# Mod weight loads moved from the GpSimd queue to ScalarE's, and DVE's mod sums placed behind its weight splits

## The diff under test

1. All loads of `mod2` chunks are issued from ScalarE's queue, 1 to 10 at the head of iteration j, 11 after the last iteration; GpSimd issues none. Their landing is counted on the semaphores of the slots like every other chunk.
2. DVE's `mod_sum` of `mod2` 5 to 10 comes behind `prepare(("up", j))` instead of ahead of it (for 4 it did already).
3. DVE's `mod_sum("mod1", 5)` comes behind `prepare(("in1", 6))` instead of ahead of it.

```diff
--- before.py
+++ after.py
@@ -339,7 +339,7 @@
             kdup_ready mask_ready as_half as_full nm_ready sink_arg sink_exp at_full at_kept_a at_kept_d
             r_ready pv_full pv_free row_ready aff_exp router_in router_w aff_ready rank_ready sel_ready wsel_full
             wsel_ready xe_full xe_low xe_high gate_full up_full silu_done hm_ready hmt_full hmt_ready y_ready sc_full x_added
-            f_ready stored decay_exp stage2_in mod_summed mod_landed0 mod_landed1 mod_landed2""".split()
+            f_ready stored decay_exp stage2_in mod_summed""".split()
         S = {n: es.enter_context(nc.semaphore(n)) for n in names}
         FREED = {"A": S["freed_a"], "D": S["freed_d"]}
 
@@ -451,29 +451,13 @@
         split = [n for n, name in enumerate(chunk_at)
                  if name[0] in ("in1", "in2", "m1", "m2", "up", "down", "out1", "out2")]
 
-        def on_gpsimd_queue(name):
-
-            return name[0] == "mod2" and name[1] >= 1
-
-        def on_scalar_queue(name):
-
-            return name[0] == "mod1" and name[1] >= 5 or name == ("mod2", 0)
-
-        def queued_parts(n):
-
-            return 0 if on_gpsimd_queue(order[n]) else len(chunks[n])
-
         def landed(eng, name):
 
             if name in early:
                 eng.wait_ge(S[f"landed{early[name][0]}"], 16)
                 return early[name][0]
             n = chunk_at[name]
-            if on_gpsimd_queue(name):
-                loads = sum(on_gpsimd_queue(order[m]) for m in range(n % RAW, n + 1, RAW))
-                eng.wait_ge(S[f"mod_landed{n % RAW}"], 16 * loads)
-                return n % RAW
-            loads = sum(queued_parts(m) for m in range(n % RAW, n + 1, RAW))
+            loads = sum(len(chunks[m]) for m in range(n % RAW, n + 1, RAW))
             eng.wait_ge(S[f"landed{n % RAW}"], 16 * loads)
             return n % RAW
 
@@ -519,6 +503,10 @@
         def summed_mods(tag, c):
 
             return c - PE_MODS + 1 + (12 - PE_MODS if tag == "mod2" else 0)
+
+        def on_scalar_queue(name):
+
+            return name[0] == "mod1" and name[1] >= 5 or name[0] == "mod2"
 
         def wait_spent(sp, n):
 
@@ -695,7 +683,7 @@
 
             early_load("x")
             for n in range(NCH):
-                if on_scalar_queue(order[n]) or on_gpsimd_queue(order[n]):
+                if on_scalar_queue(order[n]):
                     continue
                 if n >= RAW:
                     wait_spent(sp, n - RAW)
@@ -1266,7 +1254,7 @@
             def expert_chunk(it, m, rows):
 
                 sl = m % ESLOTS
-                loads = sum(queued_parts(n) for n in range(sl, NCH, RAW)) if sl < RAW else int(sl < SLOTS)
+                loads = sum(len(chunks[n]) for n in range(sl, NCH, RAW)) if sl < RAW else int(sl < SLOTS)
                 pe.wait_ge(S[f"landed{m % ESLOTS}"],
                            16 * (loads + it * (PAIR_CHUNKS // ESLOTS) + m // ESLOTS + 1))
                 return eslots[m % ESLOTS][:, :].rearrange("p (r n) -> p r n", r=rows)
@@ -1687,6 +1675,8 @@
                 A(act_high(k), act[:, k, :], ACT.Copy).then_inc(S["act_high"], 1)
 
             for j in range(UPN):
+                if j:
+                    mod_load("mod2", j)
                 for n in range(4):
 
                     f = 2 * j + n % 2 + (FT if n >= 2 else 0)
@@ -1705,7 +1695,7 @@
                 if j == UPN - 2:
                     for k in range(4):
                         round_act(k)
-            wait_full(act_e, ("up", UPN - 1, 3))
+            mod_load("mod2", 11)
             for j in range(6):
                 for k in range(4 * j + 4, min(4 * j + 8, FT)):
                     round_act(k)
@@ -2220,8 +2210,8 @@
             ve.tensor_tensor(f_tok[:, 0, :], f_sums[:, 0, :], f_sums[:, 1, :], ALU.add)
             ve.tensor_tensor(f_tok[:, 1, :], f_sums[:, 0, :], f_sums[:, 1, :], ALU.subtract).then_inc(
                 S["f_ready"], 1)
+            prepare(("in1", 6))
             mod_sum("mod1", 5)
-            prepare(("in1", 6))
             mod_columns("mod1", 4)
             mod_columns("mod1", 5)
             for g in range(FG):
@@ -2254,10 +2244,8 @@
                         conv[:, n, 0:L - 1], t[:, 1:L], cols[:, 2, f:f + 1], conv[:, n, 0:L - 1],
                         ALU.mult, ALU.add))
                     if n == 0:
-                        if j > PE_MODS:
-                            mod_sum("mod2", j)
                         prepare(("up", j))
-                        if j == PE_MODS:
+                        if j >= PE_MODS:
                             mod_sum("mod2", j)
                     if (j, n) == (UPN - 1, 1):
                         act_rest(0)
@@ -2626,10 +2614,6 @@
 
             add_parts("m1")
             sum_squares(2)
-            for c in range(1, 12):
-                n = chunk_at["mod2", c]
-                wait_spent(po, n - RAW)
-                po.dma_start(slot(n % RAW, KT), chunks[n][0]).then_inc(S[f"mod_landed{n % RAW}"], 16)
             po.wait_ge(S["mod_summed"], summed_mods("mod2", 11))
             po.dma_start(sc_pad[:, :, 0:NE], w_router_2[0].rearrange("(k p) e -> p k e", p=P)).then_inc(
                 S["router_in"], 16)
```

## The computation

```python
# end of first_block
h2 = modulate(rms_norm(x, norm2_w), sh2, sc2)
x = x + g2 * conv_ffn(h2, w_up, conv_w, conv_b, w_down)   # FFN_DIM = 2816
...
def conv_ffn(h, w_up, conv_w, conv_b, w_down):
    u = depthwise_conv3(h @ w_up, conv_w, conv_b)
    a, val = jnp.split(u, 2, axis=-1)
    return (jax.nn.gelu(a) * val) @ w_down
...
# start of second_block
mod = jax.nn.silu(c) @ w_ada[l] + b_ada[l]                 # w_ada: 1024 x 6144
sh1, sc1, g1, sh2, sc2, g2 = jnp.split(mod[:, None, :], 6, axis=-1)
...
x = x + g2 * expert_choice_ffn(h2, w_router[l], w_gate[l], w_up[l], w_down[l])   # 16 experts
```

## Baseline

| | |
|---|---|
| time, median of 3 runs | 2496.7 us (2493.79 to 2498.93) |
| profiled execution: its time, its span | 2498.93 us, 2496.7 us |
| TensorE busy | 2324.9 us (93%) |
| DVE busy | 897.7 us (36%) |
| ScalarE busy | 621.6 us (25%) |
| GpSimd busy | 146.5 us (6%) |
| chain that ended last, by engine | PE 73%, DMA 19%, DVE 4%, ACT 2% |
| 682 to 800 us of the span: TensorE, DVE, ScalarE busy | 117.73, 94.14, 44.52 us of 118.00 |

### One profiled run, no edit

The page is one execution under the profiler, slowest core; times in us unless marked ns, Lnnn a source line. Parts: engine busy times, 40 slices in busy tenths (PEclk is TensorE's granted clock), DMA queues, the critical chain, the costliest instruction groups (busy, mean ns, idle before and its releaser), DMA issues.

```text
span 2496.7 us, 25781 instructions
## 1 busy us (share of the span) xinstructions
PE 2324.9 (93%) x11168; PEld 1520.2 (61%) x11168; DVE 897.7 (36%) x1178; ACT 621.6 (25%) x876; POOL 146.5 (6%) x140
## 2 busy tenths in 40 slices
PE   6999999999999999998999997988998889898988
PEld 4874878877888878786677885434343434242434
DVE  4937445455688334545632433010000000010102
ACT  5314333243334235415533221000000000000001
POOL 0221000110000011210000020000000000000000
PEclk8999999999999999999999998999999999999998
DMA  7220444344554331210012235999999999999994
GB/s 269 101 79 1 151 160 142 122 149 169 187 183 171 136 135 68 82 65 32 1 35 101 72 131 239 423 428 428 428 427 428 427 428 427 428 427 428 428 428 171
DMA packets 111190, 570.10 MB, mean 228 GB/s; under 512 B 5390, under 2 KB 28215, under 8 KB 86503
## 3 DMA queue, kind: packets, MB, share of 16 engines
q1 hardware_dynamic: 95200, 523.57, 51.9%
q0 software_dynamic: 7152, 27.99, 3.2%
q10 hardware_dynamic: 8727, 16.91, 1.9%
HBM read 566.35 MB, written 2.10 MB: 228 GB/s over the span
## 4 chain that ended last, share of the span: by engine, by line
PE 73%; DMA 19%; DVE 4%; ACT 2%; issue 1%; ACTq 0%; SPq 0%; POOL 0%; DVEq 0%; POOLq 0%
PE ps L772 42%; DMA arena<-in_w_exp_up 9%; PE ps L1301 8%; PE ps L1364 6%; DMA arena<-in_w_exp_gate 6%; PE ps L1284 3%; DMA weights<-in_w_exp_gate 2%; PE ps L1187 1%; PE ps L1205 1%; DMA arena<-in_w_exp_down 1%; PE ps L1145 1%; DMA weights<-in_w_up 1%; PE ps L1011 1%; PE ps L1316 1%; PE ps L1164 1%
## 5 line engine op out<-in xcount | busy, mean ns | idle before, releaser
L772 PE MATMUL ps<-weights_r 128*128 128x512 f32 (+1 forms) x2784 | 860.2, 389 | 12.1 <-DVE hT_r L1929 4.0
L772 PEld LDWEIGHTS ps<-weights_r 128*128 128x128 f32 x2784 | 521.0, 189 | 125.2 <-issue 18.7
L772 PE MATMUL ps<-hT_r,weights_r 128*128 128x512 f32 x1264 | 462.6, 390 | 0.0
L1301 PE MATMUL ps<-weights,arena 128*64 128x512 f32 x768 | 355.2, 620 | 61.0 <-DMA weights<-in_w_exp_up 47.7
L1303 PE MATMUL ps<-weights,arena 128*64 128x512 f32 x768 | 355.9, 621 | 0.0
L1301 PEld LDWEIGHTS ps<-weights,arena 128*64 128x64 f32 x768 | 106.2, 142 | 290.6 <-issue 288.6
L1910 DVE TENSOR_TENSOR weights_r<-weights,weights_r 128x4096 fp32r<-128x4096 f32 (+1 forms) x46 | 197.1, 4284 | 209.2 <-ACT weights_r L1447 207.4
L772 PEld LDWEIGHTS ps<-hT_r,weights_r 128*128 128x128 f32 x1264 | 238.3, 188 | 51.0 <-issue 2.2
L772 PE MATMUL ps<-arena_r,weights_r 128*128 128x512 f32 (+1 forms) x640 | 225.1, 388 | 0.0
L1447 ACT ACTIVATE weights_r<-weights 128x4096 fp32r<-128x4096 f32 (+1 forms) x46 | 161.6, 3514 | 214.8 <-PE ps L772 118.9
L2521 DVE TENSOR_TENSOR hT<-hT,ps 128x512 f32<-128x512 f32 x32 | 22.0, 688 | 461.8 <-PE ps L1303 461.8
(11 more groups left out here) (294 smaller groups left out, 2531.6 us busy)
## 6 DMA issues: line engine op xcount, KB each, us to landing
weights<-in_w_exp_gate SPq DMA_DIRECT2D x48, 2048.0 KB, 23.1
weights<-in_w_exp_up SPq DMA_DIRECT2D x48, 2048.0 KB, 27.0
weights<-in_w_exp_down SPq DMA_DIRECT2D x48, 2048.0 KB, 27.1
weights<-in_w_in SPq DMA_DIRECT2D x18, 2048.0 KB, 8.3
arena<-in_w_exp_gate SPq DMA_DIRECT2D x16, 2048.0 KB, 27.1
arena<-in_w_exp_up SPq DMA_DIRECT2D x16, 2048.0 KB, 28.3
arena<-in_w_exp_down SPq DMA_DIRECT2D x16, 2048.0 KB, 28.5
weights<-in_w_up SPq DMA_DIRECT2D x22, 1024.0 KB, 7.7
```

Source lines behind the costliest of these rows:

```text
L772: last = pe.matmul(t, a if w_first else b, b if w_first else a, start=(k == 0 and n == 0), stop=(k == kt - 1 and n == len(pairs) - 1))
L1301: la = pe.matmul(bank(b0 + n)[0:64, :], xe[:, 2 * j + r, 0:64], wa[:, r, n * 512:(n + 1) * 512], start=start, stop=stop)
```

## A guess before measuring

The prediction took the matmul engine as the w_up stage's bound, 22.9 us a step, overtaken by a 24.7 us loop. It summed 5 + 8 = 13 us, less 0.8, and named 2508.5 us, range 2501 to 2518.

## Timing with the edit

The kernel now needs 0.88% more time.

The changed kernel takes 2518.34 us (median of 4 runs, 2514.87 to 2522.85), the kernel before 2496.89 us (median of 4): 1.0088 of it, 95% interval 1.0066 to 1.0109, so 21.5 us slower. The direction is the one that was forecast; the forecast of 2508.5 us meant 11.6 us more, and the time lies just above the range (2518).

The account below looks back on a forecast made before the run.

Parts of the forecast that it names:

- 5 us for the steps: w_up stage: a loop of 24.7 us against a step of 22.9, 1.8 us of stall in each of three steps.
- 0.8 us for w_up chunk 6: w_up stage: a gain of 0.8 us, because chunk 6 no longer waits for sum 5.
- late start of the down product: End of the w_up stage: behind split and sum, low parts of act come some 8 us after the matmul engine wants them.
- the reordering around mod1 chunk 5: Ahead of the merge gates: swaps 6.0 us of sum with 4.4 us of split, both done early; expected to bring nothing.
- DVE's sum behind the split closes a loop: w_up stage: load, copy 3.64, split 4.43, sum 6.0 us, next load; 14.2 us plus the landing, 24.7 us a step.
- The shift of the load: w_up stage: the next load, at 696.37 early in the step, goes out 4.4 us later with the sum behind the split.
- The landing in that loop: w_up load: taken as 10.5 us, from 10.8 beside a mod load, with the mod load now 2 to 4 us behind.
- landings under 8 us on the hardware queue: Strongest way to not slower: loop recovers phase, DVE on time at the down product, 2496 us; faster 0.04, same 0.08.
- nothing behind the stage gives the delay back: Behind the w_up stage: expert weights start streaming only when slots come free, so the whole delay is kept.

## Review

### Why the prediction was wrong in size and right in direction

The cause of the 21.5 us is that two things now hang on the same sum of DVE. Placed behind the split of the next weight chunk, the sum closes a loop of weight load, ScalarE copy, DVE split, DVE sum, next load. Issued by ScalarE behind a Gelu that waits for DVE, the mod load starts within 1.5 us of the weight load and doubles what is in flight, so the weight load lands in 11.0 to 12.3 us; the same four loads landed in 7.7 to 7.9 us before. The loop then takes 25.5 to 26.7 us where TensorE needs 22.7. With the place of the sum changed alone the kernel took 2509.7 us, with the loads moved alone 2504.9 us, with both 2518.3 us, and with the sum ahead and the loads issued early on the same ScalarE queue 2496.4 us.

The forecast added 5 us for the steps, took off 0.8 us for w_up chunk 6 and added 8 us for the late start of the down product: 12.2 us, which on 2496.7 us makes 2508.9 and not the 2508.5 that it named. In the profiled executions the steps cost 12.4 us, chunk 6 cost 1.7 us, the late start 7.4 us, and the down product itself 2.7 us, 24.3 us; the whole span grew by 22.0 us. What failed is above all the loss in the steps, in its size a turn and in the number of turns.

1. That the reordering around mod1 chunk 5 costs nothing: right, but not for the reason given, that sum and split are both done before the matmul engine asks. Before and after, TensorE waited 1.7 us for mod columns that DVE makes behind both. The swap costs nothing because both stand ahead of that wait in either order. The kernel that kept the swap, with sum and issue undone, timed 1.0000 of before.

2. That DVE's sum behind the split closes a loop which sets the step: right in form. The copy (3.64), the split (4.4) and the sum (6.0) were sized right, 14.2 us against 14.05 measured. The shift of the load was not: the prediction called the load at 696.37 us early in the step and had it go out 4.4 us later. It went out 14.1 us behind the start of chunk 6's step, and after the change 32.6 us behind it (716.04), 18.5 us later, because the split that now stands ahead of the sum has itself to wait for a load and a copy. With that, the lead that the loads had over TensorE is gone, and the loop's length counts in full from the first turn.

3. The landing in that loop, taken as 10.5 us: this term was mis-sized. It measured 12.27, 11.29, 11.05 and 11.03 us, with 0.4 us of SyncE's first issue ahead of it, which the sum left out. A turn took 25.9 us in the mean instead of 24.7, against a step of 22.7 instead of 22.9, so a turn lost 3.1 us and not 1.8. The prediction had the mod load 2 to 4 us behind the weight load; it came 1.5 us behind, because both are released by the same sum. With the mod loads cut to 256 KB the landing was 8.4 to 9.6 us and no step waited.

4. That three steps would stall for 1.8 us each, 5 us, less 0.8 us for w_up chunk 6: wrong in the count, and for chunk 6 in the sign. Four chunks, 7 to 10, hang on a sum behind a split, and four turns cost 12.4 us. With chunk 6's, five steps waited, 2.08, 2.31, 1.28, 2.65 and 1.05 us. The reasoning gave chunk 6 a gain because it no longer waits for sum 5; but its load hangs on sum 4, and with the w_up and mod loads now issued 0.1 us apart, and not 2.4 us, the load of chunk 5 took 13.31 us instead of 11.95, that of chunk 6 11.19 instead of 10.84, and chunk 6's step began 1.7 us later.

5. That the down product starts some 8 us late, because the low parts of act come late: right in size, and in the engine that is late. Between the last w_up step's start and the down product's, after took 31.0 us (786.89 to 817.92) and before 23.6 us (773.29 to 796.90), 7.4 us more. But TensorE's wait was for the last mod sum, whose column it multiplies first, 6.05 us; for the low parts it then waited only 0.27 us.

6. The granted clock of TensorE was missing from the sum. Steps behind waits of 2.1 to 2.7 us took 23.6 us at a mean granted clock of 0.93, against 22.05 us at 1.00, but the loop set when the next step began, so these 4.7 us came out of the waits. The down product behind a wait of 6 us took 2.7 us longer, and there nothing made up for it: this is the part that the sum lacked. The Trainium skill, TensorE: Matmul & The Clock Gate, Part 1, states that a gate halves TensorE's clock when it has been idle, 1.2 against 2.4 GHz. The trace agrees in that a mean of 0.93 is a part of the step at the lower level.

7. That landings under 8 us on the hardware queue, with DVE on time at the down product, would keep the time at 2496 us: neither came with the change, and the first alone didn't suffice. The landing depended on what else was in flight. With the sum behind the split and the mod load 5.6 to 7.3 us ahead of the w_up load, it was 7.7 to 9.0 us with ScalarE's early issue and 8.1 to 8.7 us with GpSimd's; and even then DVE was late, and TensorE waited 5.2 to 5.3 us at the down product. By the Trainium skill, DMA: Bandwidth & Descriptors, Issuing engines are not separate DMA queues, transfers from all engines run on the same 16 DMA engines and interleave. The trace agrees: 12.3 us shared against 8.4 us beside a small load.

8. That nothing behind the stage gives the delay back: right within 2 us. The stage with the down product was 24.3 us longer, the span 22.0 us. That this is so because the expert weights start streaming later was not tested.

Open: the place of the sum alone timed 12.2 us above before, while its profiled execution, the fastest of its four runs (2504.5 us), shows 10.1 us in the two stages. Which waits the other executions had isn't known.

### What to carry to other kernels

When work is moved behind something else on an in-order engine, follow what its end releases: here a weight load, then a copy, a split and the same sum again, and compare that loop, with landings measured while the other loads are in flight, with the step of the bottleneck. A DMA issue in a compute engine's program starts when that engine gets there, here at 690.77 us behind a Gelu that ran at 690.76; put it ahead of instructions that wait for another engine, or it will start together with the very load that that engine releases. Where TensorE sets the pace behind a new wait, add what its matmuls lose at a lower clock, here 1.4 us behind a wait of 6.15 us and 2.7 us behind one of 6.05 us; where a loop sets the pace, that loss only shortens the next wait.

### What the runs showed of the hardware

A w_up load of 2 MB, with a 2 MB mod load issued 1.5 us behind it on another queue, landed in 11.0 to 12.3 us, and the mod load in 11.7 to 13.4 us. Issued 5.6 to 7.3 us behind the mod load, the w_up load took 7.7 to 9.0 us, and 4.1 to 4.5 us behind it 10.0 to 11.1 us. The change of queue, GpSimd's to ScalarE's, showed no cost or gain in time of its own, 1.0000 (0.9991 to 1.0010). Waits of 1.28 and 1.05 us, each behind a mod column's 0.95 us of 128x1 matmuls, left the granted clock at 1.00; waits of 2.08, 2.31 and 2.65 us in the same place were followed by a step at a mean of 0.93, and so was one of 6.15 us with the loads moved alone.
